# The order of TensorE's steps between scan, attention and the w_o_ssm product

### What does this kernel compute?

```python
h = rms_norm(x, g_pre_mix[l]) * (1.0 + scale1) + shift1
q_lat, kv_lat, k_rope, z, xbc, dt_raw, gate_a, gate_b = split_cols(h @ w_in[l], IN_SIZES)
attn = mla_attention(q_lat, kv_lat, k_rope, ...) @ w_o_attn[l]
ssm = mamba2_mixer(z, xbc, dt_raw, ...) @ w_o_ssm[l]     # scan, gate by silu(z), rms norm per group
merged = jax.nn.sigmoid(gate_a) * attn + jax.nn.sigmoid(gate_b) * ssm
x = x + gate1 * rms_norm(merged @ w_out[l], g_post_mix[l])
h2 = rms_norm(x, g_pre_mlp[l]) * (1.0 + scale2) + shift2
ff = jnp.square(jax.nn.relu(h2 @ w_ff1[l])) @ w_ff2[l]
x = x + gate2 * rms_norm(ff, g_post_mlp[l])
```

### Which lines change?

In the blocks no piece of w_o_ssm is left. The drain becomes a list written by hand: the four pieces of the first part, the two of the second and the two of the third stand between steps of scan, attention and w_o_attn, and the two `gains` steps (norm weights spread over tokens) stand around the last fold.

```diff
-    attention = [[("sc",)], [], [("turn_p", 0), ("turn_p", 1)], [("turn_p", 2), ("turn_p", 3)], [("pv",)], [("uv",)]]
...
         if fill and filled * Y_FILL < (at + 1) * pieces_in:
             filled += 1
             fill_in()
-        elif not fill and ("yrep", 0) in order and of_part[0]:
-            order.append(of_part[0].pop(0))
         order.append(("silu", kind, f))
-    fill = pieces("oa", 0)
-    while any(later) or fill:
-        later.append([])
-        order += later.pop(0)
-        order += attention.pop(0) if attention else []
-        ready = [p for p in range(Y_LAST) if of_part[p] and ("yrep", p) in order]
-        if ready:
-            order.append(of_part[ready[0]].pop(0))
-        elif fill and ("uv",) in order:
-            fill_in()
-    order += sum(of_part, []) + [("ev", "ob", 0), ("fold", "ob", 0)]
+    oa = pieces("oa", 0)
+    drain = [("yrms", 1), ("state", 6), ("turn", "X", 14), ("sc",), of_part[0][0],
+             ("yrep", 1), ("y", 6), ("turn", "X", 15), of_part[0][1],
+             ("state", 7), ("turn_p", 0), ("turn_p", 1), of_part[0][2],
+             ("y_t", 6), ("y", 7), ("turn_p", 2), ("turn_p", 3), of_part[0][3],
+             ("pv",), ("y_t", 7), ("y_gate", 2), of_part[1][0], ("uv",), of_part[1][1],
+             ("yrms", 2), oa[0], ("yrep", 2), oa[1], oa[2], oa[3], ("ev", "oa", 0),
+             of_part[2][0], ("fold", "oa", 0), of_part[2][1], ("ev", "ob", 0),
+             ("gains", 0), ("fold", "ob", 0), ("gains", 1)]
+    assert set(sum(later, [])) <= set(drain)
+    order += drain
     units = GEMM_UNITS["out"]
-    order += [("gains", 0), ("gains", 1)]
     order += [("mm", "out", 0, 0, units), ("ev", "out", 0)]
```

### What does the profiler show before the change?

One profiled execution on the slowest core, in us unless ns is written; L12 is line 12 of the kernel. 1 busy time (PEld: TensorE's weight loads), 2 busy tenths in 40 slices (PEclk: granted clock), 3 DMA queues, 4 the chain that ended last, 5 costly groups with the idle time before them and its releaser, 6 DMA issues.

```text
span 454.9 us, 5345 instructions; the slowest of 8 cores (449.4 to 454.9 us)
## 1 busy us (share of the span) xinstructions
PE 402.4 (88%) x1933; PEld 239.5 (53%) x1933; DVE 209.1 (46%) x441; ACT 134.2 (30%) x219; POOL 112.5 (25%) x79
## 2 busy tenths in 40 slices
PE   3347679999799999999999999999988987899995
PEld 1346546647636676666766666675344542333331
DVE  4789153544925756657559575735531012100001
ACT  3644554425162333222242223212212021011000
POOL 0187453314303254323244334401000000000000
PEclk9999999999959999999999999999989898699998
DMA  7999999664627869998789777799996599999992
GB/s 185 290 326 325 331 317 334 229 252 139 186 93 210 250 218 265 306 264 240 237 252 296 214 271 216 231 279 322 335 337 205 147 288 331 327 342 319 334 328 103
DMA packets 33580, 119.13 MB, mean 262 GB/s; under 512 B 3857, under 2 KB 4497, under 8 KB 33554
## 3 DMA queue, kind: packets, MB, share of 16 engines
q1 hardware_dynamic: 33554, 118.78, 83.1%
HBM read 118.51 MB, written 0.26 MB: 261 GB/s over the span
## 4 chain that ended last, share of the span: by engine, by line
PE 62%; issue 16%; DMA 9%; DVE 7%; SPq 4%; ACT 2%; POOL 0%; POOLq 0%; DVEq 0%; ACTq 0%
PE bank L760 26%; PE bank L821 15%; DMA raw<-in_w 9%; PE bank L780 3%; SPq L666 3%; PE c_ps L773 2%; DVE raw L1199 2%; PE bank L935 2%; PE bank L950 2%; PE bank L885 2%; DVE cv L1289 1%; PE bank L794 1%; PE bank L936 1%; PE bank L792 1%; PE bank L829 1%
## 5 line engine op out<-in xcount | busy, mean ns | idle before, releaser
L760 PE MATMUL bank<-h_parts,whi 128*128 128x512 f32 x384 | 121.5, 398 | 2.4 <-POOL wlo L563 2.4
L563 POOL TENSOR_TENSOR wlo<-raw,whi 128x1024 fp32r<-128x1024 f32 x24 | 63.7, 2655 | 138.6 <-ACT whi L558 138.6
L760 PEld LDWEIGHTS bank<-h_parts,whi 128*128 128x128 f32 x384 | 70.2, 188 | 35.7 <-issue 18.7
L760 PE MATMUL bank<-h_parts,wlo 128*128 128x512 f32 x192 | 74.9, 390 | 0.0
L1289 DVE SCALAR_TENSOR_TENSOR cv<-bank,vec,cv 128x255 f32<-128x255 f32 (+1 forms) x144 | 58.3, 471 | 18.9 <-ACT cv L1049 18.9
L1199 DVE CUSTOM_DVE_ANT_0 raw<-raw,c_rep,vec 128x1024 f32<-128x1024 f32 x32 | 51.6, 1639 | 0.0
L821 PE MATMUL bank<-raw,h_own 128*64 128x512 f32 (+1 forms) x192 | 42.5, 569 | 0.0
L760 PEld LDWEIGHTS bank<-h_parts,wlo 128*128 128x128 f32 x192 | 36.0, 188 | 8.0
L558 ACT ACTIVATE whi<-raw 128x1024 fp32r<-128x1024 f32 (+1 forms) x28 | 28.5, 1016 | 16.8 <-DMA raw<-in_w 16.6
L1247 DVE TENSOR_SCALAR ms_own<-bank 128x1 f32<-128x1 f32 x3 | 0.5, 154 | 69.7 <-PE bank L990 69.7
L1056 ACT ACTIVATE cv<-cv 128x512 f32<-128x512 f32 x24 | 15.2, 632 | 50.5 <-DVE cv L1289 50.5
(11 more groups left out here) (233 smaller groups left out, 503.0 us busy)
## 6 DMA issues: line engine op xcount, KB each, us to landing
raw<-in_w SPq DMA_DIRECT2D x173, 512.0 KB, 9.1
late<-in_w SPq DMA_DIRECT2D x44, 512.0 KB, 15.2
xt<-in_xt SPq DMA_DIRECT2D x4, 512.0 KB, 7.6
raw<-in_w SPq DMA_DIRECT2D x4, 352.0 KB, 12.5
con<-in_con SPq DMA_DIRECT2D x1, 454.0 KB, 17.7
x_own<-in_xo SPq DMA_DIRECT2D x1, 256.0 KB, 17.1
out<-tmp SPq DMA_DIRECT2D x2, 128.0 KB, 1.8
row<-in_row SPq DMA_DIRECT2D x1, 160.0 KB, 16.9
```

The costliest lines, as they stand in the source:

```text
L563: eng.tensor_tensor(wlo[:, s % RING, 0:n], raw[:, SPLITS[s] % RAW, 0:n], whi[:, s % RING, 0:n].bitcast(F32), ALU.subtract).then_inc(done, 1)
L760: ins = pe.matmul(out[:, :], wx[:, s % RING, cols], hx[:, k, :], start=k == 0 and m == 0, stop=k == KC - 1 and m == 2)
```

### How long did it take before?

| | before |
|---|---|
| median of 3 runs | 455.74 us (455.37 to 456.77) |
| the profiled execution | 456.75 us, span 454.9 us |
| PE busy | 402.4 us (88%) |
| DVE, ACT, POOL busy | 209.1, 134.2, 112.5 us |
| bytes by DMA | 119.13 MB, mean 262 GB/s |
| L760, the `pre` products, whi part | 121.5 us in 384 matmuls |
| L821, the pieces of w_o_ssm and others from the first slots | 42.5 us in 192 matmuls |

### What was expected?

TensorE was taken to bound the kernel where the change acts. Waits of 6.6 us plus 2.6 of slowed work, less about 0.5, with the weight stream limiting the gain to 7.5, turned 455.74 into 448.2 us, range 445.2 to 452.8.

### What happened to the run time?

The kernel now needs 0.87% less time.

The changed kernel took 452.52 us (median of 6 runs) beside 455.75 us for the kernel before; the ratio is 0.9913, with a 95% interval of 0.989 to 0.9937, so it is about 4 us faster. The profiled execution took 451.9 us, its span was 450.1 us where the one before had 454.9.

A forecast was written before the change was run, and what follows sets the result against it.

The forecast's parts named there:

- 6.6 us of waits behind short chains of scan and attention: Drain behind the blocks: pieces placed ahead of each wait remove softmax norm, turned probabilities, o_lat, o_own and fold waits, 6.6 us.
- 2.6 us of work slowed behind them: Drain: two pieces right behind waits took 2.91 and 3.60 us instead of 1.94; full pace saves 2.6 us more.
- 0.5 for a new wait: Ahead of the norm's sums, where the fourth piece stood: a new wait costing about 0.5 us.
- TensorE alone would end near 447: End of kernel: 9.2 us saved less about 0.5 puts TensorE's end near 447 if the weight stream is left aside.
- the first slow piece: Drain: a piece right behind a wait that ran 2.91 us where one of eight takes 1.94 at full clock.
- pieces in the blocks cost their full length: Last four blocks: TensorE is busy without a break, so a w_o_ssm piece there costs its full 1.94 us.
- the stream would end 5 to 6 us earlier: Weight transfers: uv and w_o_attn free slots some eight earlier, so the stream was estimated to end 5 to 6 us earlier.
- 3 us of slack: End of kernel: stream ended about 446.6, three before TensorE stopped near 450, letting the end follow by 7.5 us.
- the eight held units: Slot ring through attention: held pieces keep eight slots longer, which could stall the stream longer than before; about 458 us.
- uv and w_o_attn freeing their slots earlier: Slot ring in attention: uv and w_o_attn free their slots some eight earlier, against the eight slots kept longer.
- The path to slower: Attention to last layer: full slots stall the stream, every weight is waited for at lower clock; about 458 us, slower 0.06.

### Why was the prediction right on the cause and too high on the gain?

The forecast was 448.2 us, 7.5 us faster; measured were 452.5 us (4 us faster), near the upper end of the stated range, and in a later session 448.9 (6.3 us faster). The direction and the two parts of the account, waits that go and a stream that takes some of it back, were right; the size of the second part was not.

**What TensorE saves.** The prediction added 6.6 us of waits behind short chains of scan and attention and 2.6 us of work slowed behind them, less 0.5 for a new wait, and said TensorE alone would end near 447. This held in its total. All those waits are gone from the trace, no piece of eight in the drain runs at the lower pace on any core, and the changed kernel with the last 8 units of w_ff2 cut short, so that no product waits for weights, took 446.4 us beside 455.3, 8 to 9 us less. The new wait was there: 0.27 us ahead of the norm's sums, and 0.40 more ahead of the product `out`, which has one gains step (1.1 us) between it and the last fold where it had two (1.9). One item was left out and one was read from a single core: the `state` step behind the first slow piece took 2.67 us before the change instead of 2.00, and the second slow piece (3.60 us) stood on the slowest core alone, while the seven others took 1.94. Counted on the slowest cores, 5.9 us of waits and 3.3 of slowed work went, 9.2 of the 10.1 us by which `out` starts earlier; in the mean of the cores it starts 7.9 us earlier.

**That pieces in the blocks cost their full length.** Right: before the change TensorE was busy throughout the last projections, and after it the last one ends 6.2 us earlier in the mean of the cores, about the 5.6 us of three pieces. Three of the four moved pieces had stood ahead of its end; the fourth stood just behind it.

**What the stream of weights takes back.** The prediction said the stream would end 5 to 6 us earlier, that it had 3 us of slack, and that the end could follow by 7.5. This step failed. It was mis-sized twice. The stream ended 3.3 us earlier on the core compared, core 4 (last landing near 447, then near 443.7). And the slack was taken from the mean share of 16 engines, 0.44 of the last 15 us, as if they all stopped at 446.6 and TensorE needed nothing after that; but the share falls over several microseconds, 0.88, 0.45, 0.10, and the unit that lands last still has to be multiplied. On that core the last product ended at 449.4, so from the last landing near 447 the slack was about 1.5 us once that unit's own 0.9 is taken off. 3.3 and 1.5 make 4.8; the last sum moved by 4.6. The changed kernel therefore waited 3.1 us for its last weights on the slowest core, and needed 81.2 us from the start of `out` to the last sum where 75 to 76 were needed before. The main cause of the measured outcome is this pair: the new order lets TensorE start `out` 10.1 us earlier on the slowest core, and the weights of the last product, which come at the stream's own pace, take 5.2 of them back. Cutting the last 8 units short shows the cause: it ended the waits, and `out` to the last sum fell from 77.1 to 75.6 us in the mean of the cores, with 2 to 2.5 us off the kernel's time. That was in the later session, where the stream took back only this much; the larger loss of the first session is read from its trace alone.

**What holds the stream.** The prediction named the eight held units (the weights of the four moved pieces) as the danger and counted on uv and w_o_attn freeing their slots earlier. The rows fit the second half: the stream's stop during attention shrank from five microseconds and more to about two on core 4. With the transfers of the held units cut to a sixteenth, the time stayed within 1 us, and the saved transfer time turned into idle time of the stream. With two of the four pieces put back among the blocks, the new stop of the stream during the last projection vanished, the next stop grew, and the kernel took 452.5 us instead of 448.9, as TensorE again waited 2.06 us ahead of a state and on five of eight cores ran slower behind it. In the two profiled executions, which lie 5.8 us apart, the last sum comes 5.0 us later in the mean of the cores; the later start of `out` makes 3.8 of that and the longer way from there 1.2.

**The path to slower.** The stream did stop anew for full slots, as feared, but the run with the held units' transfers cut short lengthened that stop and changed the time by no more than 1 us. The cost came at the end of the stream.

**What stays open.** Why 32 units were issued over 51.7 us in one session and over 49.1 in another, no run shows. The kernel before with its last units cut short was not run at a clock of 0.97, so that its own gain from that cut is known only at 0.88 (none) and from its waits (0 to 0.34 us). The Trainium skill, "Perfetto Trace Analysis", section "Roofline", gives 358 GB/s as one core's share of the memory when both cores of a pair use it. Where the share is near 1, the traces have 258 to 362 GB/s over ten microseconds, mostly below that figure, and up to 438 in a single microsecond; they do not show what bounds the stream. That a kernel with a shorter stream of weights, or more slots, would keep the whole 8 to 9 us was not tried.

### What carries over to other kernels?

Where a transfer stream of fixed slots feeds the last products, ask of every saving on the compute engine when the stream would finish, and count it from the last unit's landing, not from the mean share of the DMA engines. Here a stop of the stream that was followed by another stop cost next to nothing, so look at what lets the stream go on after its last stop. Independent pieces are worth most ahead of the waits of a serial chain, where here they also kept the clock up; four pieces of 1.9 us and a reordering of the rest removed 6.6 us of waits from the drain for 0.7 of new ones, and with the slowed work behind them 8 to 9 us.

### What did the hardware show that was not expected?

Sessions on different chips differ by more than the change is worth. The kernel before took 455.8 and 455.3 us in two sessions, and 487.4 in a third on another chip. There TensorE was granted 0.81 in long stretches in which it was busy all the time (200 to 250 and 410 to 460 us), and a piece took 2.28 to 2.33 us instead of 1.94; in the other sessions the same work ran at 1.00. Even there single cores were granted 0.97 in some runs of the kernel before and spanned 447 to 452 us, so whether the chip or its state at the time made the difference is open. At the low clock TensorE, not the stream, set the end: with the held units' transfers cut the changed kernel gained 9.7 us (one run) with no wait for weights, while the changed kernel itself gained 4 and 6.3 us in the other sessions. In the changed kernel with two pieces put back among the blocks, a wait of 2.06 us in the drain was followed by a state of 3.33 to 3.47 us instead of 2.00 on five of eight cores, with a lower granted clock around it, and by one of 1.99 us on the other three. The same short pause did not always bring the clock down.
